# Other column splits of the down product in three FFN rounds of a fused decoder step

## What was changed

In rounds 3, 5 and 7 of layer 0 the down product is made in strips of 512, 512 and 8 columns, of 430, 430 and 172, and of 258 four times. All other rounds keep 344 three times. The add of each strip takes the same columns, the wait for the low part names the third of 344 columns in which the strip ends, and the waits on a round's last strip name its new number.

```diff
+        WIDTHS = {(0, 3): (512, 512, 8), (0, 5): (430, 430, 172), (0, 7): (258, 258, 258, 258)}
+
+        def down_columns(l, i):
+
+            widths = WIDTHS.get((l, i), (CW, CW, CW))
+            return [slice(sum(widths[:n]), sum(widths[:n + 1])) for n in range(len(widths))]
+
+        def last_column(l, i):
+
+            return len(down_columns(l, i)) - 1
...
-                    for c in range(NC3):
+                    for c, w in enumerate(down_columns(l, i)):
                         for k in range(KT):
                             eng.wait_ge(tensor_steps, e.at(f"ff{i}_d{c}{k}"))
                             if i:
-                                eng.wait_ge(vector_steps, e.at(f"ff{i - 1}_add{c}{k}"))
+                                eng.wait_ge(vector_steps, e.at(f"ff{i - 1}_add{last_column(l, i - 1)}{k}"))
...
-                            tt(x[:, k, cs(c)], bank[...][:, 0:CW], x[:, k, cs(c)], ALU.add
+                            tt(x[:, k, w], bank[...][:, 0:w.stop - w.start], x[:, k, w], ALU.add
...
-                    for c in range(NC3):
-                        eng.wait_ge(vector_steps, e.at(f"ff{i}_low1{c}"))
+                    for c, w in enumerate(down_columns(l, i)):
+                        eng.wait_ge(vector_steps, e.at(f"ff{i}_low1{(w.stop - 1) // CW}"))
...
-                                eng.wait_ge(vector_steps, e.at(f"ff{i - 1}_add2{KT - 1}"))
+                                eng.wait_ge(vector_steps, e.at(f"ff{i - 1}_add{last_column(l, i - 1)}{KT - 1}"))
...
                             for j in range(2):
-                                last = column(bank[banks[n % len(banks)]][:, 0:CW], s[j], slice(128 * k, 128 * k + 128),
-                                              mh[:, j, cs(c)], ml[:, j, cs(c)], j == 0, j == 1)
+                                last = column(bank[banks[n % len(banks)]][:, 0:w.stop - w.start], s[j], slice(128 * k, 128 * k + 128),
+                                              mh[:, j, w], ml[:, j, w], j == 0, j == 1)
```

More of the change, by code:

```diff
@@ L1658, in _ @@
                             n = c * KT + k
-                            tt(x[:, k, cs(c)], bank[(DOWN_LAST if i == NR - 1 else DOWN)[n % (4 if i == NR - 1 else 2)]][:, 0:CW], x[:, k, cs(c)], ALU.add
+                            tt(x[:, k, w], bank[(DOWN_LAST if i == NR - 1 else DOWN)[n % (4 if i == NR - 1 else 2)]][:, 0:w.stop - w.start], x[:, k, w], ALU.add
                                ).then_inc(vector_steps, e.step(f"ff{i}_add{c}{k}"))
```

## The computation

```python
D_MODEL = 1024; SEQ = 1024; DEPTH = 2; DEC_BATCH = 8; DEC_SEQ = 1
D_FF = -(-8 * D_MODEL // (3 * 256)) * 256            # 2816
...
    mixed = jnp.concatenate([ya, yb.astype(ya.dtype)], axis=-1) @ W['w_out'][l]
    x = x + mixed
    h2 = rmsnorm(x, W['ffn_norm'][l])
    x = x + (jax.nn.silu(h2 @ W['w_gate'][l]) * (h2 @ W['w_up'][l])) @ W['w_down'][l]
```

## The kernel as it stood

| | |
|---|---|
| time, median of 3 runs | 2845.28 us (2844.91 to 2847.25) |
| span of the profiled execution | 2845.2 us |
| TensorE (PE) busy | 2745.1 us, 96% |
| weight loads (PEld) busy | 2600.1 us, 91% |
| VectorE (DVE) busy | 1549.4 us, 54% |
| ScalarE (ACT) busy | 842.4 us, 30% |
| GpSimd (POOL) busy | 592.7 us, 21% |
| shares of the chain that ended last | PE 80%, DVE 13%, ACT 4%, issue 2% |
| down product, three matmul lines, 1056 of each | 323, 319 and 321 ns mean, for both layers |
| residual adds (line 1659) | 528 of 516 ns mean |

### One profiled run, no edit

One profiled execution on the slowest core, in us unless ns is written; L12 is line 12 of the kernel. 1 busy time (PEld: TensorE's weight loads), 2 busy tenths in 40 slices (PEclk: granted clock), 3 DMA queues, 4 the chain that ended last, 5 costly groups with the idle time before them and its releaser, 6 DMA issues.

```text
span 2845.2 us, 49543 instructions
## 1 busy us (share of the span) xinstructions
PE 2745.1 (96%) x20804; PEld 2600.1 (91%) x20804; DVE 1549.4 (54%) x2783; ACT 842.4 (30%) x1809; POOL 592.7 (21%) x291
## 2 busy tenths in 40 slices
PE   8999979899999999999999998898999999999998
PEld 7989758799999999999998896787999999999998
DVE  7684698866333333333477757988563333333334
ACT  4362345524111111111424624354331111111112
POOL 2111300223222222222221131003222222222223
PEclk9999969999999999999999997799999999999999
DMA  4102200322111111111230121013211111111111
GB/s 164 38 26 69 94 9 21 109 81 83 45 45 48 50 45 45 45 45 45 80 105 31 29 87 65 9 31 125 84 60 45 45 45 45 45 51 54 46 45 60
DMA packets 57739, 163.19 MB, mean 57 GB/s; under 512 B 9520, under 2 KB 24368, under 8 KB 56752
## 3 DMA queue, kind: packets, MB, share of 16 engines
q1 hardware_dynamic: 54064, 151.59, 16.6%
q0 software_dynamic: 3456, 8.45, 1.0%
HBM read 137.20 MB, written 21.77 MB: 56 GB/s over the span
## 4 chain that ended last, share of the span: by engine, by line
PE 80%; DVE 13%; ACT 4%; issue 2%; DMA 0%; SPq 0%; POOL 0%; DVEq 0%; ACTq 0%
PE bank L1711 23%; PE bank L1713 22%; PE bank L1712 22%; ACT a_scores L673 1%; DVE a_stats L1137 1%; DVE a_scores L1134 1%; PE bank L2115 1%; PE bank L1970 1%; PE bank L2035 1%; DVE act_low L1023 1%; DVE c_NT L1307 1%; DVE a_stats L1139 1%; PE bank L1733 1%; PE bank L2046 1%; PE bank L1787 1%
## 5 line engine op out<-in xcount | busy, mean ns | idle before, releaser
L1711 PE MATMUL bank<-act_high,w_high 128*128 128x344 f32 x3504 | 1142.1, 326 | 22.6 <-DVE act_low L1023 13.6
L1713 PE MATMUL bank<-act_high,w_low 128*128 128x344 f32 x3504 | 1121.9, 320 | 0.0
L1712 PE MATMUL bank<-act_low,w_high 128*128 128x344 f32 x3504 | 1120.9, 320 | 0.0
L509 POOL TENSOR_TENSOR w_low<-w_raw,w_high 128x1024 fp32r<-128x1024 f32 x200 | 493.3, 2473 | 1751.2 <-ACT w_high L609 1747.0
L1711 PEld LDWEIGHTS bank<-act_high,w_high 128*128 128x128 f32 x3504 | 661.6, 189 | 42.6 <-POOL w_low L509 17.2
L1712 PEld LDWEIGHTS bank<-act_low,w_high 128*128 128x128 f32 x3504 | 660.5, 188 | 5.0 <-issue 2.4
L1713 PEld LDWEIGHTS bank<-act_high,w_low 128*128 128x128 f32 x3504 | 661.1, 189 | 0.0
L1659 DVE TENSOR_TENSOR resid<-bank,resid 128x344 f32<-128x344 f32 x528 | 270.5, 516 | 210.4 <-PE bank L1713 210.4
L609 ACT CAST w_high<-w_raw 128x1024 fp32r<-128x1024 f32 x200 | 206.5, 1043 | 528.1 <-PE bank L1713 526.6
L1711 PE MATMUL bank<-f_mid_high,w_high 128*128 128x344 f32 x1056 | 340.8, 323 | 4.0 <-DVE resid L1659 4.0
L1713 PE MATMUL bank<-f_mid_high,w_low 128*128 128x344 f32 x1056 | 339.3, 321 | 0.0
(11 more groups left out here) (273 smaller groups left out, 2820.2 us busy)
## 6 DMA issues: line engine op xcount, KB each, us to landing
w_raw<-wts SPq DMA_DIRECT2D x200, 512.0 KB, 3.6
resid<-x SPq DMA_DIRECT2D x3, 1376.0 KB, 9.4
att_high_keep<-a_high_tmp SPq DMA_DIRECT2D x8, 516.0 KB, 2.7
att_keep<-proj SPq DMA_DIRECT2D x8, 516.0 KB, 2.6
act_high<-att_high_keep POOLq DMA_DIRECT2D x2, 2064.0 KB, 9.1
act_low<-att_keep POOLq DMA_DIRECT2D x6, 688.0 KB, 4.6
x_keep<-resid SPq DMA_DIRECT2D x3, 1376.0 KB, 6.2
o_y<-resid SPq DMA_DIRECT2D x2, 1376.0 KB, 5.7
```

Source lines behind the costliest of these rows:

```text
L509: eng.tensor_tensor(wl[s][:, :], raw[s][:, :], wh[s][:, :].bitcast(F32), ALU.subtract).then_inc(w_low, 1)
L1711: mm(out, wh[s][:, wcols], act_h, start=start, stop=False)
L1712: mm(out, wh[s][:, wcols], act_l, start=False, stop=False)
L1713: return mm(out, wl[s][:, wcols], act_h, start=False, stop=stop)
```

## On the chip

New time over old: 1.0056, so slower.

| | before | after |
|---|---|---|
| time, median | 2845.41 us (2844.91 to 2847.25) | 2862.69 us (2860.95 to 2863.08) |
| ratio, 95% interval | | 1.0056 [1.0045, 1.0068] |
| span of the profiled execution | 2845.2 us | 2860.9 us |
| start of the first down product of layer 0 | 712.38 us | 714.22 us |
| from there to TensorE's first matmul behind the last one of layer 0 (below: the FFN time) | 707.84 us | 722.02 us |

The change costs 17.3 us by the medians and 15.7 us by the two spans, of which 14.2 us lie in the FFN rounds of layer 0. The 1.8 us ahead of them are not the change's: in the thirteen kernels profiled for this study, whatever they changed, the first down product started between 712.2 and 715.8 us. Layer 1 takes 1425.0 us before and 1424.7 after.

The account below looks back on a forecast made before the run. TensorE was taken as the bound, busy 99.8 of 100 us. Matmul work 6.3, entry 2.0, round 7's first wait 0.3 and the turn 0.2 sum to 8.8 us, 2854 us; predicted 2854.5 us, range 2850.5 to 2863.5.

Parts of the forecast that it names:

- the sign: Whole kernel: slower at chance 0.86, within 0.2% at 0.13, faster by over 0.2% at 0.01.
- the sum: Rounds 3, 5 and 7 together: 6.3 + 2.0 + 0.3 + 0.2 = 8.8 us added.
- The floor under a narrow matmul: Down products: an 8-column matmul with a 128x128 weight load still costs 0.103 us, set by the load.
- the widths above it: Wide down-product matmuls: 0.015 us on top of the columns, so 0.228 us in round 3, 0.194 in 5, 0.122 in 7.
- the case that 0.158 us is the weight load's pace: Down products: narrow strips would cost 0.158 us per matmul too, sum near 17 us; no chance of its own given.
- narrow ones run at a lower rate: Down products: widths well under 344 (172) streamed slower, as plain fp32 elsewhere; sum near 17 us, no own chance.
- the case for no slowdown: Down products: load largely hidden, 0.05 us at 8 columns, 0.087 at 172; 2850 us; within 0.2% at chance 0.13.
- The entry wait: Start of down products in rounds 3 and 5: first strip past column 344 waits for the low part, 1.2 us each.
- What it gives back: Rounds 3 and 5: the wait for the first residual add is won back, 0.2 us each.
- the turn from 512 to 8 columns: Inside round 3's down product, between strips: costs perhaps 0.2 us.
- the first wait: Round 7, first residual add: the wait grows by about 0.3 us, as the first two tiles are shorter.
- later adds: Residual adds after the first in the changed rounds: stay hidden, no time added.

## Looking back

### Why the sign was right and the sum 5 us short

**What made the kernel slower.** The three changed rounds cost 14.2 us of the measured 17.3 us, and 0.4 us more come outside the profiled span with round 7's fourth strip. The rest lies in stages ahead of the rounds and in the spread of the kernel before, whose median was 2845.4 us in the first runs and 2847.4 us in 25 later ones. Of the 14.2 us, 9.7 belong to the split in 512, 512 and 8. Its largest part, about 5.3 us, is almost wholly the 48 matmuls of 8 columns, which cost 0.111 us each instead of the 4 ns that their columns are worth: the 144 matmuls take 96 x 0.2355 + 48 x 0.111 = 27.9 us for 22.65. Next, 3.3 us come from TensorE's clock, which fell to half behind these matmuls.

**The floor under a narrow matmul was right, the widths above it slightly wrong.** The forecast took 0.015 us on top of the columns in every wide matmul and as the floor 0.105 us at 8 columns and 0.115 at 172. Measured, the cost above the floor is near to proportional: 0.455 to 0.465 ns per column from 258 to 512, so 0.2355 us and not 0.228 at 512 (0.231 in two other kernels), and 0.111 us at 172 and 8. That puts the work of the 512, 512, 8 split at +5.3 us where +4.2 was said, that of 430, 430, 172 at +1.4 us as said, and that of 258 four times at +0.4 us where +0.7 was said (192 x 0.120 us). With six strips of 172 in one round the floor held over 288 matmuls (33.3 us for 23.2), and with 512, 260 and 260 the work stayed that of 344. The Trainium skill, TensorE: Matmul & The Clock Gate, section LDWEIGHTS (loading the stationary operand), gives a weight load as P/1.2 ns for P columns, by which we estimate 107 ns for 128; the narrow matmuls start 111 ns apart, which agrees to 4%. Its section Back-to-back issue gap gives N/2.4 + 2.5 ns for an isolated matmul of N columns, an estimate of 146 ns at 344; in the rows here they start 157 ns apart, and the measurement decides.

**The range held for another reason than the one it was made for.** It reached up to 2863.5 us for the case that 0.158 us is the weight load's pace, so that narrow matmuls cost 0.158 us too, or that narrow ones run at a lower rate: a sum near 17 us. The measured 17.3 us looks like it and is not: matmuls of 258 columns start 0.120 us apart, those of 172 and of 8 columns 0.111. Nor did the case for no slowdown hold, a largely hidden load with 0.05 us at 8 columns. That the time, 0.8 us under the upper bound, lies in the range is in part luck: the clock's 3.3 us and the 3 us outside the changed rounds stood in no sum.

**The missing term was the clock.** No step of the forecast had TensorE's clock in it. About 4.6 us after the 8-column matmuls began, the granted clock went from full to half and stayed there for 6.8 us; the 8-column matmuls then started 0.213 us apart and the 344-column ones of the next round, unchanged code, 0.287 us. That cost 0.9 us in the strip and 2.4 us behind it. The other traces show that the narrow strip brings it down and not chance: with that split alone it fell again (10.2 us); with the 8-column strip put first, it fell 4.4 us into that strip and stayed low into the 512-column matmuls; with 480, 480 and 72 it fell 3.4 us into the 72-column matmuls. In all five kernels with a strip of 8 or 72 columns it fell, 2.5 to 4.7 us after the strip's start, and in none of the eight others did it fall in the FFN rounds of layer 0. With 172 columns over 33 us, and with 512, 260 and 260, it stayed full. So neither loads that set the pace nor uneven strips are enough; the engine was recorded busy in 4.38 of the 4.60 us before the clock fell, which did not foretell it. A sign of it stood in the trace of the kernel before: in an earlier stage matmuls of 2 columns, recorded busy for all of 11 us, ran at half clock, 0.213 us from start to start. The same page of the Trainium skill, section What's actually happening, has the clock follow how busy the engine has lately been; here the record says busy, and it fell. The record's matmul ends are modelled, and what exactly is counted these runs do not show.

**The entry wait was right in cause.** The forecast had a first strip that crosses column 344 wait 1.2 us for the low part of the second third. It was 1.40 us in both rounds (46.67 us for 45.27 in the products ahead). With the low part of the second third made before the last third's product, both waits were gone (45.28 and 45.27 us). What it gives back was set too low: 0.2 us was said, but a down product of 344 columns takes 0.58 us more than its matmuls' 22.65 (23.23 us), some 0.4 us of it the late first add (22.81 us where that is mended), and the wide first strips of rounds 3 and 5 lose none of it. So the net is 0.8 us per round where 1.0 was said.

**The turns and the short tiles.** At the turn from 512 to 8 columns TensorE waited 0.36 us for the add of a 512-column tile, where 0.2 was said; the turn from 430 to 172 cost 0.2 us more, for which the forecast had no term. In the round of 258 columns the first wait grew by 0.36 us, and 0.3 was said. The forecast held later adds hidden. They were not quite: in fourteen tiles the first or second matmul started some 0.07 us late, which we read as waiting for the add that empties the bank; no run with more banks tested that. This is 1.1 of that round's 1.75 us. With the last third's low part put behind the first add, the round took 0.75 us less and still 24.22 us, 1.4 over its neighbours, which is what these delays and the width add up to.

**Summed.** The forecast had 8.8 us, the rounds show 14.2. By round, without the clock: 512, 512 and 8 cost 6.4 us for the 5.4 forecast, 430, 430 and 172 cost 2.7 for 2.4, four times 258 cost 1.8 for 1.0; the clock adds 3.3 where nothing was forecast. Of the other 3.1 us, 0.4 come with round 7's four strips, outside the span; the rest is not the change's.

**A reason of ours that fell.** After the result we held that the first residual add comes late because two low parts stand before it on VectorE. With one of them moved earlier the down products kept their 23.24 us. The chain went through ScalarE's rounding of the last third: VectorE stood waiting for it with an add ready to run behind it. With the last third's low part put behind the first add, every down product takes 22.8 us and the kernel 2837.5 us, for 2845.8 before (ratio 0.9969 [0.9957, 0.9980]).

### What to carry to other kernels

Cost a strip's matmul as the larger of two: columns times the measured rate, and the weight load's floor. Splits that stay above the floor cost the same work, and a narrow remainder costs as much as a strip of 240 columns (0.111 us / 0.457 ns = 243). After a run of very narrow matmuls look at the granted clock in the stage behind it; most of the loss can lie in code that nobody touched (2.4 of 3.3 us here). In an in-order queue an item that waits for another engine holds up everything behind it: move it behind the work that is already possible, not just the items before it.

### What the runs showed of the hardware

- At half clock a 344-column matmul costs 0.287 us, which is one column per cycle at 1.2 GHz; at full clock it costs 0.157 us, 1.10 cycles of 2.4 GHz per column, and 1.08 to 1.12 at 258, 430 and 512 columns. Full clock is worth a factor of 1.83 here and not 2. Why the last tenth is missing stays open. At half clock 512 columns cost 0.427 us, again one column per cycle.
- The floor goes with the clock: 0.111 us at full and 0.213 us at half, at 8 and at 72 columns.
- The same strip loses a different time to the half clock from one profiled run to the next: 3.3 us in the changed kernel, 4.9 us in each of two others with the same 8-column strip, where the low stretch lasted 10.2 us and not 6.8.
